# Retention heads: the value projection's first chunk starts with the context tiles

### What is the reference?

```python
qx, kx, vx, gx = jnp.split(hx @ w_in, [D, 2 * D, 4 * D], axis=-1)
qx = _to_bhld(_axial_rope(qx.reshape(B, T, RET_HEADS, RET_DK)))
kx = _to_bhld(_axial_rope(kx.reshape(B, T, RET_HEADS, RET_DK))) * k_scale
vx = _to_bhld(vx.reshape(B, T, RET_HEADS, RET_DV))
...
kc, vc = jnp.split(hc @ w_in[:, D:4 * D], [D], axis=-1)
kc = _to_bhld(kc.reshape(B, Lc, RET_HEADS, RET_DK)) * k_scale
vc = _to_bhld(vc.reshape(B, Lc, RET_HEADS, RET_DV))
```

### What was edited?

In chunk 4 of every head (`s == 1 and cc == 0`) TensorE takes the token tiles in the order 4, 5, 0, 1, 2, 3 and no longer 0 to 5. All other chunks keep their order. Every tile keeps its wait, its bank and its matmuls.

```diff
-                        for t in range(NX if s == 2 else NTOK):
+                        tiles = [NX, NX + 1] + list(range(NX)) if s == 1 and cc == 0 else range(NX if s == 2 else NTOK)
+                        for t in tiles:
                             if cc == 0:
 
                                 if s == 0 and t < NX:
                                     pe.wait_ge(o_read, h * NX + t + 1)
                                 elif s == 1 and t < NX:
                                     pe.wait_ge(rope_read, h * NX + t + 1)
                                 elif s == 1:
                                     pe.wait_ge(kc_read, h * NC + t - NX + 1)
```

### What does the profiler show before the change?

The page is one execution under the profiler, slowest core; times in us unless marked ns, Lnnn a source line. Parts: engine busy times, 40 slices in busy tenths (PEclk is TensorE's granted clock), DMA queues, the critical chain, the costliest instruction groups (busy, mean ns, idle before and its releaser), DMA issues. The chain is left out here.

```text
span 2098.1 us, 26321 instructions
## 1 busy us (share of the span) xinstructions
PE 1924.5 (92%) x8522; PEld 1530.8 (73%) x8522; DVE 1556.4 (74%) x1515; ACT 1068.1 (51%) x988; POOL 183.9 (9%) x227
## 2 busy tenths in 40 slices
PE   6699999999779789999999999687899999999993
PEld 1477777786668568888888888576588888888882
DVE  4774857667433578989898988455698989898985
ACT  4313131212231366767676766433576767676762
POOL 0012323132300200000000000200200000000002
PEclk9699999999989699999999999797999999999997
DMA  9274665666362489999999997422999999999994
GB/s 362 100 245 127 221 185 175 211 197 222 100 251 74 193 345 393 380 394 375 390 378 392 375 394 291 160 82 86 358 389 380 392 376 393 377 391 388 373 386 150
DMA packets 137838, 600.71 MB, mean 286 GB/s; under 512 B 15375, under 2 KB 27575, under 8 KB 87500
## 3 DMA queue, kind: packets, MB, share of 16 engines
q1 hardware_dynamic: 113658, 516.88, 63.5%
q0 software_dynamic: 11184, 39.37, 5.7%
q10 hardware_dynamic: 12964, 44.06, 5.3%
HBM read 547.27 MB, written 52.99 MB: 286 GB/s over the span
## 5 line engine op out<-in xcount | busy, mean ns | idle before, releaser
L1294 DVE TENSOR_TENSOR moe_wl<-raw,moe_wh 128x2048 fp32r<-128x2048 f32 x388 | 874.3, 2288 | 81.4 <-ACT moe_wh L1210 79.0
L1210 ACT ACTIVATE moe_wh<-raw 128x2048 fp32r<-128x2048 f32 x388 | 718.5, 1909 | 159.2 <-DVE tok L1396 75.9
L324 PE MATMUL moe_pg<-moe_wh,moe_xh 128*128 128x512 f32 x528 | 211.9, 401 | 2.6 <-DVE moe_xl L1300 2.1
L324 PE MATMUL heads_pj<-heads_wh,hTh 128*128 128x512 f32 (+1 forms) x512 | 198.0, 387 | 14.0 <-DVE heads_rt L733 7.5
L326 PE MATMUL moe_pg<-moe_wh,moe_xl 128*128 128x512 f32 x528 | 209.0, 396 | 0.0
L325 PE MATMUL moe_pg<-moe_wl,moe_xh 128*128 128x512 f32 x528 | 208.7, 395 | 0.0
L324 PE MATMUL moe_pu<-moe_wh,moe_xh 128*128 128x512 f32 x512 | 206.4, 403 | 0.0
L324 PE MATMUL moe_pd<-moe_wh,moe_hh 128*128 128x512 f32 x512 | 205.0, 400 | 0.0
L325 PE MATMUL moe_pu<-moe_wl,moe_xh 128*128 128x512 f32 x512 | 203.7, 398 | 0.0
L326 PE MATMUL moe_pu<-moe_wh,moe_xl 128*128 128x512 f32 x512 | 203.6, 398 | 0.0
L326 PE MATMUL moe_pd<-moe_wh,moe_hl 128*128 128x512 f32 x512 | 202.6, 396 | 0.0
(11 more groups left out here) (299 smaller groups left out, 2810.2 us busy)
## 6 DMA issues: line engine op xcount, KB each, us to landing
raw<-in_moe_w_gate_dram SPq DMA_DIRECT2D x132, 1024.0 KB, 7.0
raw<-in_moe_w_up_dram SPq DMA_DIRECT2D x128, 1024.0 KB, 7.2
raw<-in_moe_w_down_dram SPq DMA_DIRECT2D x128, 1024.0 KB, 8.7
head_raw<-in_w_mod_dram SPq DMA_DIRECT2D x80, 512.0 KB, 4.5
ys_scr<-tok ACTq DMA_DIRECT2D x34, 512.0 KB, 8.5
head_raw<-in_ret_w_in_dram SPq DMA_DIRECT2D x32, 512.0 KB, 4.9
tok<-xs_scr ACTq DMA_DIRECT2D x32, 512.0 KB, 7.8
xs_scr<-heads_zero POOLq DMA_DIRECT2D x25, 512.0 KB, 7.2
```

What stands on the lines that cost most here:

```text
L324: pe.matmul(out, lhs[0], rhs[0], start=start, stop=False)
L1210: act.activation(wh[:, c % RING:c % RING + 2], raw[:, c % RAW:c % RAW + 2], ACT.Copy).then_inc(hi, 1)
L1294: dve.tensor_tensor(wl[:, c % RING:c % RING + 2], raw[:, c % RAW:c % RAW + 2], f(wh[:, c % RING:c % RING + 2]), ALU.subtract).then_inc(lo, 1)
```

### How fast was the old version?

| | |
|---|---|
| time, median of 3 runs (lowest, highest) | 2102.08 us (2100.98, 2103.05) |
| the profiled execution's own time | 2099.94 us |
| its span | 2098.1 us |
| TensorE matmuls busy | 1924.5 us, 92% |
| VectorE busy | 1556.4 us, 74% |
| ScalarE busy | 1068.1 us, 51% |
| GpSimd busy | 183.9 us, 9% |
| mean granted TensorE clock | 0.952 |

### What did the forecast say?

TensorE was taken as nearly always busy in the heads, with chunk 8 bound by VectorE's chain to v. Removed 7.5 us, given back about 7.5 us, sum 0: 2101.8 us, range 2098.5 to 2104.0.

### Did it help?

The edit hardly moved the run time (+0.26%).

| | before | after |
|---|---|---|
| median (lowest to highest), 10 runs each | 2102.76 us (2100.98 to 2107.16) | 2109.69 us (2104.32 to 2113.49) |
| ratio, 95% interval | | 1.0026 (1.0014 to 1.0038) |
| span of the profiled execution | 2098.1 us | 2111.7 us |
| TensorE matmuls busy | 1924.5 us | 1931.7 us |

The change made the kernel slower, by 0.26% or 6.9 us in the median. The profiled execution after is the slowest of its ten, and that before (2099.94 us) is faster than any of its ten, so their spans differ by 13.6 us, more than the medians do; the traces are compared stage by stage. TensorE does the same 8522 matmuls and is busy for 7.2 us more.

A forecast was written before the change was run, and what follows sets the result against it.

The forecast's parts named there:

- TensorE's waits on the rotation before chunk 4: Chunk 4, heads two to four: most of the 7.5 us of waits vanish, some 2.5 us per head.
- VectorE's chain up to chunk 8: Before chunk 8: does not hang on chunk 4, so TensorE comes some 2.5 us earlier and waits those there.
- The faster outcome that was held against it: Loads and VectorE's chain before chunk 8 move up with TensorE: 7.5 us won, about 2094.6 us; chance 0.09 (faster by over 0.2%).
- The step that failed: Chunk 4 to chunk 8: 7.5 us removed, about 7.5 us given back, sum 0, a few tenths of us left at most.
- nothing added: Chunk 4's new tile order adds no time, since the context banks are free in time; size 0.

### Why was the prediction wrong?

**What held.** It was predicted that TensorE's waits on the rotation before chunk 4 would mostly vanish: they went from 7.5 to 0.9 us. (It spoke of one stop per head; the 7.5 us were two in each of heads two to four, 2.7, 2.0 and 2.9 us a head.) It was predicted that VectorE's chain up to chunk 8 (a load of weights, their low part, a row copy, then v's low part) does not hang on chunk 4 and that TensorE would wait for v's low part there, so that nothing is won. The trace after shows new waits of 6.8 us on v's low part and 3.8 us on the fifth modulation sum (6.7 and 1.1 us in a second trace of the changed kernel), with a load still ending ScalarE's wait ahead of that chain. The faster outcome that was held against it, all 7.5 us won, did not come.

**The step that failed** is the sum: 7.5 us removed, 7.5 us given back, nothing added, 0 in all. It priced a microsecond of waiting the same wherever it stands, and it gave as the only reason for "nothing added" that the context banks are free in time, with no term for TensorE's clock. The runs showed 0 to 2.8 us a head in its place, and 6.9 us in the median. Before the change each of heads two to four had its waits in pieces with full work between them: in the second head 1.27 us before tile 0 and 1.41 us before tile 2 of chunk 4, and nothing but the usual 1 us of the sum's small matmuls before chunk 8. The change joined them in the one place where TensorE already had next to nothing to do: 1.25 us idle, the sum's two matmuls with one output row, 2.25 us idle. Behind that the granted clock fell from 1.00 to 0.50, from 2.4 to 1.2 GHz, for some 3 to 7 us, and TensorE was then the engine that the others followed: the loss is still there at the head's end, where VectorE's statistics of the output start later by it.

**The main cause, with its numbers.** The slower clock behind the pause before chunk 8 is the loss. Between VectorE's start on v's low part and its statistics of the output heads two to four take 49.4 to 49.7 us where the clock stays up (once 50.1, with the old pauses put back) and 50.8 to 52.2 us where it fell. In the first trace of the changed kernel that makes 1.6 + 2.5 + 2.8 = 6.9 us in heads two to four, and the median went up by 6.9 us. That the two agree to a tenth is luck, as that execution was the slowest of its ten, 13.6 us longer than the one traced before. But in three traces of the changed order the heads lost 6.9, 4.5 and 2.8 us, and the medians of the same programs went up by 6.9, 4.9 and 3.2 us over the kernel before. Three comparisons on the chip bear it out. With the new order kept but TensorE held up in chunk 4 as before, the kernel took 2103.05 us beside 2102.95 for the kernel before: it is not the order. With the changed kernel's pause filled by 14 matmuls that nothing reads, in the three heads that have the pause, it took 2100.65 us, and without them, otherwise the same, 2106.29 us: 5.6 us back for 42 matmuls more, and no run without them as fast as the slowest with them. And the pause without a fall of the clock costs nothing: in one trace of the changed order two heads had the pause and kept the clock, and took 49.46 and 49.41 us. The rival, that TensorE's early arrival delays VectorE and the loads ahead of chunk 8, cost 2.8 us in the first trace, from the rotation's start to v's low part, and came again in neither of the two other traces (0.3 us more and 0.6 us less than before).

The Trainium skill, TensorE: Matmul & The Clock Gate, section "What's actually happening", says that a monitor sets TensorE's clock by how busy the array has been recently, with the throttled level as the default that activity releases. This case's traces agree: 1.00 with full work, 0.50 after 4.5 us with two small matmuls in the second head of the changed kernel, 1.00 again after some microseconds of matmuls.

**The range.** It reached to 2104.0 us, with a chance of 0.04 for slower by over 0.2%. Whether a fall comes, and for how long, varies: behind the same kind of pause the clock stayed up in two heads, fell briefly in four (about 1.5 us lost each) and for longer in three (2.5 to 2.8 us each), in three traces of the changed order. That can add to the scatter, but is not all of it: the changed kernel's ten runs cover 9.2 us and the ten before 6.2 us, yet 35 later runs of the kernel before cover 10.4 us. The Trainium skill, TensorE: Matmul & The Clock Gate, section "What's actually happening", also says that the monitor's timing does not start anew with the work, so that one kernel can be throttled differently from run to run; the heads with and without a fall behind equal pauses agree with that, though no run here shows the monitor itself.

**What stays open.** The 5.6 us that the fill in three heads gave back are shown by the times, but not placed by the traces: the one trace without the fill has a single fall in the heads (2.8 us), and the trace with it is the shorter one only behind the heads, by 6.9 us, in code that neither program changes. With the context tiles in the middle, the kernel took 2104.94 us, 2 us more than before, and its trace has no fall of the clock in the heads. With the pause filled in all four heads, in the first of which the fill costs 3.2 us as there is no pause, the kernel took 2107.73 us: 3.3 us were given back, 1.6 us short of what the change costs on that chip. Its interval, 2.1 to 5.9 us over the kernel before, also holds the 3.2 us that would be left if all were given back. Whether the kernel with the fill in three heads is really faster than the one before (0.9992, interval to 1.0001) is not settled either.

### What carries over to other kernels?

Before you move TensorE's work into a wait, see where the wait goes: if the next engine's chain is fixed, the idle time moves on, and joined to another thin stretch it can halve the clock of the work behind it. Before the change the short pauses with full matmuls between them cost only themselves (once, with the old pauses put back, the clock fell behind them too); nearly the same microseconds in one place brought slow matmuls on top in seven heads of nine. Where a pause can't be avoided, put work that is ready into it, or leave the pauses apart. Judge by the medians of many runs, as one trace is one draw of where the clock falls, and read the granted clock in windows of a few microseconds, as the profile's 40 slices of some 50 us nearly hide a fall of 3 us.

### What did the hardware show that was not expected?

- The longest idle time before a fall at chunk 8 was only 2.3 us. In the second trace of the changed kernel the second head hardly waited before the sum: two matmuls of one output row (1.02 us) and 2.23 us of waiting for v were followed by a clock of 0.72 in the mean of the next 6 us.
- With the new order and the old pauses put back, two of 1.11 and 1.97 us with 3.0 us of full work between them were once followed by a fall as well: the clock was 0.58 in the mean of the 4 us behind.
- Equal pauses do not bring equal clocks. Idle time and the sum's two matmuls together lasted 3.3 and 3.4 us in two heads of the changed kernel whose clock fell, and 3.4 and 3.6 us in two heads of the changed order whose clock stayed at 1.00.
- A matmul stream at clock 0.50 gets through 13 matmuls of 128x512 in 6 us (the fourth head of the changed kernel with the first head's program written apart), at 1.00 through 26 to 33.
